# Rows instead of spread-out constants: gate bias, masks and own x in a one-layer audio trunk

### Which function is being tuned?

```python
mod = silu(c) @ ada_w + ada_b                    # sh1, sc1, gt1, sh2, sc2, gt2
h = rms_norm(x, norm_mix_g) * (1.0 + sc1) + sh1
x_rnn, g_rnn, x_pool, g_br = split(h @ w_in + b_in)
ya = rg_lru(causal_dwconv(x_rnn, conv_w, conv_b), ...) * gelu(g_rnn)
yb = multiscale_pool(x_pool, pool_w, pool_b, pool_scale)   # trailing means over 2, 4, 8, 16
gate_a, gate_b = split(sigmoid(g_br))
x = x + gt1 * ((gate_a * (ya @ proj_a) + gate_b * (yb @ proj_b)) @ w_out)
h = rms_norm(x, norm_ffn_g) * (1.0 + sc2) + sh2
u_act, u_lin = split(causal_dwconv(h @ w_up, ffn_conv_w, ffn_conv_b))
x = x + gt2 * ((silu(u_act) * u_lin) @ w_down)
return rms_norm(x, final_g)
```

### What does the change do?

The gate bias (4,096 values) and the masks and counts come as one row each, on one partition, and GpSimd's `partition_broadcast` spreads them to the partitions. The masks come in two parts: the recurrence's edge masks early, the pooling's masks and counts later, into space that the modulation's sums leave. The token mask becomes a column of the parameters. The own part of x is copied on the chip by GpSimd as each quarter of x arrives, ahead of VectorE's scaling in place. Around the residual's last block, its update and square move behind one more split of the next weights. At the end, the turn of the last but one block follows the last product, and the last turn is ahead of the sum of squares before it.

```diff
-    x_own_t = dram("x_own_t", [P, NT, EXT])
-    consts = dram("consts", [P, NCONST])
-    gate_bias = dram("gate_bias", [EXT, NT, 2 * P])
+    consts_early = dram("consts_early", [1, NEARLY])
+    consts_later = dram("consts_later", [1, NLATER])
+    gate_bias = dram("gate_bias", [1, NT, 2 * P])
...
-            sp.dma_start(const[:], consts).then_inc(consts_in, 16)
+            sp.dma_start(const[0:1], consts_early).then_inc(const_in, 16)
...
-                if key in (("gr", 3, 0), ("gr", 3, 2), ("gb", 0, 1), ("gb", 0, 3)):
-                    n = (("gr", 3, 0), ("gr", 3, 2), ("gb", 0, 1), ("gb", 0, 3)).index(key)
-                    sp.dma_start(gate_b_in[:, 4 * n:4 * n + 4], gate_bias[:, 4 * n:4 * n + 4]).then_inc(bias_in[n], 16)
+                if key == ("xp", 0, 2):
+                    sp.wait_ge(acc_summed, len(BLOCKS))
+                    sp.dma_start(const2[0:1], consts_later).then_inc(later_in, 16)
+                if key == ("gr", 3, 0):
+                    sp.dma_start(gate_b_in[0:1], gate_bias).then_inc(bias_in, 16)
...
-                if key == ("gb", 1, 0):
-
-                    sp.wait_ge(pooled_lo_made, len(WINDOWS))
-                    sp.dma_start(x_own[:], x_own_t).then_inc(x_own_in, 16)
...
+            for q in range(NQ):
+                qs = slice(q * QT, (q + 1) * QT)
+                pool.wait_ge(x_in[q], 16)
+                pool.tensor_copy(x_own[:, qs], xT[:, qs, E0:]).then_inc(x_kept, 1)
+            pool.wait_ge(const_in, 16)
+            pool.partition_broadcast(const[:], const[0:1]).then_inc(const_spread, 1)
             pool.wait_ge(h_lo_ready, NT)
             pool.memset(z[:, :, 0:PAD], 0.0).then_inc(pads_ready, 1)
+
+            pool.wait_ge(later_in, 16)
+            pool.partition_broadcast(const2[:], const2[0:1]).then_inc(later_spread, 1)
+            pool.wait_ge(bias_in, 16)
+            for n in range(NQ):
+                pool.partition_broadcast(gate_b_in[:, 4 * n:4 * n + 4], gate_b_in[0:1, 4 * n:4 * n + 4], channels=EXT
+                                         ).then_inc(bias_spread, 1)
...
-                    if k == (0 if chunk[0] == "end" or chunk in (("dn", GROUPS - 3), ("ua", 0)) else 1) and before in turn_at:
+                    if k == (chunk[1] // (NQ - 1) if chunk[0] == "end" else chunk not in (("dn", GROUPS - 3), ("ua", 0))) and before in turn_at:
                         turn(before)
...
+            turn(("end", NQ - 1))
             square_sums(NQ - 2)
-            turn(("end", NQ - 1))
             square_sums(NQ - 1)
...
-                    if chunk == ("ua", 0) and k == 2:
+                    if chunk == ("ua", 0) and k == 3:
                         after_turn(before)
                         load_root()
-                    if chunk == ("ul", 0) and k == 0:
+                    if chunk == ("ul", 0) and k == 1:
                         second_norm_root()
...
                 for t in tiles:
+                    v.wait_ge(x_kept, t // QT + 1)
                     v.tensor_tensor(xT[:, t], xT[:, t], rstd1, ALU.mult).then_inc(xn_ready, 1)
...
-                    v.wait_ge(x_own_in, 16)
+                    v.wait_ge(x_kept, NQ)
...
-                    if chunk == ("ua", 0) and k == 1:
+                    if chunk == ("ua", 0) and k == 2:
                         after_turn(before)
-                    if chunk == ("ua", 0) and k == 2:
+                    if chunk == ("ua", 0) and k == 3:
                         later(before)
```

More of the change, by code:

```diff
@@ L62 @@
          ("conv_b", NT), ("ba", NT), ("bx", NT), ("lam", NT), ("pool_b", PT), ("pool_s", PT), ("g_ffn", NT),
-         ("g_out", NT)]
+         ("g_out", NT), ("in_range", 1)]
 PARTS_FFN = [("ffn_w", FFN_TAPS * 2 * FT), ("ffn_b", 2 * FT)]
@@ L79 @@
 EDGES = CORES - 1
-MASK_AT, ROW_AT, EDGE_AT, FIRST_AT = 0, POOLED, POOLED + 1, POOLED + 1 + EDGES * (TAPS - 1)
-COUNT_AT = FIRST_AT + EDGES
+EDGE_AT, FIRST_AT = 0, EDGES * (TAPS - 1)
+NEARLY = FIRST_AT + EDGES
+MASK_AT, COUNT_AT = 0, POOLED
 OUTSIDE_AT = COUNT_AT + len(WINDOWS) * EXT
-NCONST = OUTSIDE_AT + FFN_TAPS - 1
+NLATER = OUTSIDE_AT + FFN_TAPS - 1
 SHIFTED = EXT + 1
@@ L336, in build @@
         o4 = max(o4, t)
-        x_own, t2 = at("x_own", [P, NT, EXT], F32, after_rows)
-        assert t2 <= after_rows + 4 * (5 * QT * OWN + EXT)
         conv_a, t2 = at("conv_a", [P, QT, OWN], F32, after_rows)
@@ L351, in build @@
         par, o = at("par", [P, NPAR], F32, o4)
-        const, o = at("const", [P, NCONST], F32, o)
+        x_own, o = at("x_own", [P, NT, EXT], F32, o)
+        const, o = at("const", [P, NEARLY], F32, o)
         mod, o = at("mod", [P, 6 * NT], F32, o)
@@ L365, in build @@
         h_rec, o = at("h_rec", [P, NT, EXT], F32, o)
[L366 to L369, removed]
+        tap_sum, t2 = at("tap_sum", [P, 2 * FT], F32, o)
+        tap_out, t2 = at("tap_out", [P, FFN_TAPS - 1, 2 * FT], F32, t2)
+        shift_b, t2 = at("shift_b", [P, QT], F32, t2)
+        shift_e, t2 = at("shift_e", [P, FFN_TAPS - 1, QT], F32, t2)
+        const2, t2 = at("const2", [P, NLATER], F32, t2)
+        assert t2 <= o + 4 * 2 * AC
         acc, o = at("acc", [P, 2, AC], F32, o)
@@ L415, in inv_count @@
         def inv_count(g):
-            return const[:, COUNT_AT + g * EXT:COUNT_AT + (g + 1) * EXT]
+            return const2[:, COUNT_AT + g * EXT:COUNT_AT + (g + 1) * EXT]
         def acc_bank(chunk):
@@ L486, in build @@
         hi_made, lo_made, unit_done = sem("hi_made"), sem("lo_made"), sem("unit_done")
-        params_in, consts_in, x_in = sem("params_in"), sem("consts_in"), [sem(f"x_in{q}") for q in range(NQ)]
-        x_own_in, bias_in, out_done = sem("x_own_in"), [sem(f"bias_in{n}") for n in range(NQ)], sem("out_done")
+        params_in, const_in, later_in, x_in = sem("params_in"), sem("const_in"), sem("later_in"), [sem(f"x_in{q}") for q in range(NQ)]
+        x_kept, bias_in, out_done = sem("x_kept"), sem("bias_in"), sem("out_done")
+        const_spread, later_spread, bias_spread = sem("const_spread"), sem("later_spread"), sem("bias_spread")
         const_ready, sig_c, cact_ready = sem("const_ready"), sem("sig_c"), sem("cact_ready")
@@ L1222, in mask_edges @@
             def mask_edges(h):
+                v.wait_ge(const_spread, 1)
                 v.wait_ge(z_made, 2 * (h + 1))
@@ L1281, in out_of_product @@
                         v.wait_ge(gate_made, i - 1)
-                    v.wait_ge(bias_in[n], 16)
+                    v.wait_ge(bias_spread, n + 1)
                     first = 4 * n + (2 if name == "gb" else 0)
@@ L1302, in shift_taps @@
                 tap = [col("ffn_w", t * 2 * FT, 2 * FT) for t in range(FFN_TAPS)]
-                outside = [const[:, OUTSIDE_AT + j:OUTSIDE_AT + j + 1] for j in range(FFN_TAPS - 1)]
+                outside = [const2[:, OUTSIDE_AT + j:OUTSIDE_AT + j + 1] for j in range(FFN_TAPS - 1)]
                 step(v.tensor_tensor(tap_sum[:], tap[0], tap[1], ALU.add))
@@ L1382, in windows @@
                 if j == 0:
-                    v.wait_ge(consts_in, 16)
+                    v.wait_ge(later_spread, 1)
                 v.wait_ge(xp_made, j + 1)
-                step(v.tensor_tensor(xp[:, ts], xp[:, ts], each(const[:, MASK_AT:MASK_AT + POOLED], QT), ALU.mult))
+                step(v.tensor_tensor(xp[:, ts], xp[:, ts], each(const2[:, MASK_AT:MASK_AT + POOLED], QT), ALU.mult))
                 for g in (2 * j, 2 * j + 1):
@@ L1426, in token_scale @@
                 step(v.reciprocal(token[0:EXT], token[0:EXT]))
-                v.tensor_tensor(token[0:EXT], token[0:EXT], const[0:EXT, ROW_AT:ROW_AT + 1], ALU.mult).then_inc(token_ready, 1)
+                v.tensor_tensor(token[0:EXT], token[0:EXT], par[0:EXT, PLACE["in_range"]:PLACE["in_range"] + 1], ALU.mult).then_inc(token_ready, 1)
             def add_down(n):
@@ L1606 @@
     shared = {
-        "params": np.ascontiguousarray(np.concatenate([by_tile(params[n]) for n, _ in PARTS], 1)),
         "params_ffn": np.ascontiguousarray(np.concatenate([by_tile(params[n]) for n, _ in PARTS_FFN], 1)),
         "gate_bias": np.ascontiguousarray(np.broadcast_to(
-            b_in0[gates_at:].reshape(2, NQ, 2, 2 * P).transpose(1, 0, 2, 3).reshape(1, NT, 2 * P), (EXT, NT, 2 * P))),
+            b_in0[gates_at:].reshape(2, NQ, 2, 2 * P).transpose(1, 0, 2, 3).reshape(1, NT, 2 * P), (1, NT, 2 * P))),
         "ada_w": np.ascontiguousarray(blocks(ada, slice(None), AC, AT)[BLOCKS]),
@@ L1632 @@
         pos = np.arange(start, end)
-        const = np.zeros((P, NCONST), np.float32)
-        const[:, MASK_AT:MASK_AT + POOLED] = pos[P0:] >= 0
+        const, const2 = np.zeros((1, NEARLY), np.float32), np.zeros((1, NLATER), np.float32)
+        const2[:, MASK_AT:MASK_AT + POOLED] = pos[P0:] >= 0
         edges = OWN * np.arange(1, CORES)
         const[:, EDGE_AT:FIRST_AT] = (pos[edges][:, None] + np.arange(1 - TAPS, 0) >= 0).reshape(-1)
-        const[:, FIRST_AT:COUNT_AT] = pos[edges] != 0
-        const[0:EXT, ROW_AT] = pos[E0:] >= 0
```

(11 more changed lines are left out.)

### What did one profiled run look like?

How to read it: one execution, slowest core, us unless ns; L and a number is a source line. 1 busy time by engine, 2 the same in 40 slices (tenths; PEclk the granted TensorE clock), 3 DMA queues, 4 the chain that set the end, 5 groups by cost and what they waited for, 6 DMA issues and landing times.

```text
span 1106.6 us, 11057 instructions; the slowest of 8 cores (1099.8 to 1106.6 us)
## 1 busy us (share of the span) xinstructions
PE 974.0 (88%) x4312; PEld 572.5 (52%) x4312; DVE 806.0 (73%) x847; ACT 588.5 (53%) x541; POOL 4.7 (0%) x16
## 2 busy tenths in 40 slices
PE   4549689999999779999899989999898889888996
PEld 1116367777777446565555545554454445444542
DVE  3455389788898879977878888796567656756862
ACT  2131346665566778675666667674435443544631
POOL 0000000000000000000000000000000000000001
PEclk9759699999999889889999999999998899988999
DMA  9999999999999999989999999999999999999995
GB/s 293 345 345 335 339 341 340 283 342 344 338 337 337 337 346 323 335 320 337 344 336 349 348 344 332 339 338 341 349 342 341 349 340 337 349 343 342 349 341 182
DMA packets 37728, 369.37 MB, mean 334 GB/s; under 512 B 4108, under 2 KB 6060, under 8 KB 7468
## 3 DMA queue, kind: packets, MB, share of 16 engines
q1 hardware_dynamic: 37388, 368.40, 97.3%
q10 hardware_dynamic: 288, 0.26, 0.1%
HBM read 368.12 MB, written 0.52 MB: 333 GB/s over the span
## 4 chain that ended last, share of the span: by engine, by line
PE 51%; DMA 30%; DVE 9%; ACT 6%; issue 2%; SPq 1%; DVEq 0%; ACTq 0%
DMA raw<-w_ua 11%; PE ps L604 9%; PE ps L605 9%; PE ps L606 9%; DVE w_lo L1170 7%; DMA raw<-ada_w 7%; PE ps L610 7%; PE ps L612 6%; PE ps L611 6%; ACT w_hi L875 4%; DMA raw<-w_gb 4%; DMA raw<-w_gr 3%; PE ps L629 3%; DMA raw<-w_dn 2%; DMA raw<-w_pb 1%
## 5 line engine op out<-in xcount | busy, mean ns | idle before, releaser
L1170 DVE TENSOR_TENSOR w_lo<-raw,w_hi 128x2048 fp32r<-128x2048 f32 (+1 forms) x209 | 464.6, 2246 | 110.0 <-ACT w_hi L875 108.7
L875 ACT ACTIVATE w_hi<-raw 128x2048 fp32r<-128x2048 f32 (+1 forms) x209 | 385.2, 1874 | 225.4 <-DMA raw<-w_ua 74.6
L605 PE MATMUL ps<-w_hi,h_hi 128*67 128x512 f32 (+2 forms) x704 | 286.7, 407 | 0.0
L606 PE MATMUL ps<-w_lo,h_hi 128*67 128x512 f32 (+2 forms) x704 | 286.2, 407 | 0.0
L604 PE MATMUL ps<-w_hi,h_hi 128*67 128x512 f32 (+1 forms) x480 | 197.0, 410 | 45.3 <-DVE w_lo L1170 45.2
L1184 DVE SCALAR_TENSOR_TENSOR acc<-raw,cact,acc 128x1024 f32<-128x1024 f32 x92 | 118.0, 1283 | 52.0 <-DMA raw<-ada_w 50.3
L606 PEld LDWEIGHTS ps<-w_lo,h_hi 128*67 128x67 f32 (+2 forms) x704 | 100.8, 143 | 69.8 <-issue 8.4
L605 PEld LDWEIGHTS ps<-w_hi,h_hi 128*67 128x67 f32 (+2 forms) x704 | 101.1, 144 | 63.2 <-issue 7.4
L604 PEld LDWEIGHTS ps<-w_hi,h_hi 128*67 128x67 f32 (+1 forms) x480 | 68.4, 142 | 103.7 <-DVE w_lo L1170 60.4
L610 PE MATMUL ps<-h_hi,w_lo 128*128 128x512 f32 x256 | 104.4, 408 | 8.5 <-DVE h_lo L1163 4.8
L604 PE MATMUL ps<-w_hi,h_lo 128*66 128x512 f32 (+1 forms) x224 | 92.8, 414 | 13.2 <-DVE w_lo L1170 13.2
(11 more groups left out here) (167 smaller groups left out, 781.3 us busy)
## 6 DMA issues: line engine op xcount, KB each, us to landing
raw<-ada_w SPq DMA_DIRECT2D x96, 1024.0 KB, 18.7
raw<-w_ua SPq DMA_DIRECT2D x22, 2048.0 KB, 13.5
raw<-w_ul SPq DMA_DIRECT2D x22, 2048.0 KB, 16.4
raw<-w_dn SPq DMA_DIRECT2D x18, 2048.0 KB, 12.9
raw<-w_x SPq DMA_DIRECT2D x16, 1024.0 KB, 17.1
raw<-w_gb SPq DMA_DIRECT2D x8, 2048.0 KB, 14.3
raw<-w_ga SPq DMA_DIRECT2D x8, 2048.0 KB, 15.0
raw<-w_pa SPq DMA_DIRECT2D x8, 2048.0 KB, 13.0
```

Of the source, the lines that this page charges most:

```text
L605: pe.matmul(out, a_hi, b_hi, start=False, stop=False)
L606: return pe.matmul(out, a_hi, b_lo, start=False, stop=stop)
L875: act.activation(hi, full, ACT.Copy).then_inc(hi_made, 1)
L1170: v.tensor_tensor(lo, full, hi.bitcast(F32), ALU.subtract).then_inc(lo_made, 1)
```

### What were the times without the change?

| | before |
|---|---|
| time, median of 3 runs | 1113.86 us (1112.56 to 1114.74) |
| the profiled execution's own time | 1108.46 us |
| span of its slowest core (all cores) | 1106.6 us (1099.8 to 1106.6) |
| TensorE busy | 974.0 us, 88% |
| VectorE busy | 806.0 us, 73% |
| ScalarE busy | 588.5 us, 53% |
| GpSimd busy | 4.7 us |
| read from HBM | 368.12 MB, 333 GB/s over the span |
| queue of the loads | 37388 packets, 97.3% of the 16 engines' time |
| granted TensorE clock, mean | 0.936 |

### What was predicted before the run?

The prediction took the kernel to be bound by the bytes it reads. Its terms, 5.2 + 0.3 + 0.5 = 6.0 us saved, gave 1107.9 us, with a range of 1104.5 to 1112.5 us.

### What happened to the run time?

The kernel needs nearly the same time, 0.34% more.

| | before | after |
|---|---|---|
| time, median of 21 runs each | 1111.67 us | 1114.90 us |
| ratio after / before | | 1.0034, 95% interval 1.0021 to 1.0048 |
| span of the profiled execution, slowest core | 1106.6 us | 1109.7 us |
| spans of its eight cores, mean | 1104.5 us | 1105.2 us |
| VectorE busy | 806.0 us | 809.9 us |

The change reads 1.79 MB less and is 3.8 us slower by the ratio (3.2 by the medians).

What follows compares the result with a forecast made beforehand.

Steps and rivals of the forecast that it cites:

- The loads bound the kernel, and VectorE has idle time in each stretch, so it can follow: Whole kernel: DMA busy at 343 GB/s from 736 to 1045 us; TensorE and VectorE can follow if weights come sooner.
- 1.8 MB less are 5.2 us: Gate bias, own x and mask loads: 1.815 MB taken out, at 343 GB/s worth 5.2 us of a full queue.
- the extra 1 us for short pieces: From 439 to 505 us: if the loads' short pieces partly cause the 329 GB/s rate, up to 1 us more returns.
- The waits for GpSimd end long before their use, so I count nothing: Masks and gate bias: their waits on GpSimd end long before use, so nothing was counted for them.
- The contrary case: Gate bias spreads, about 10 us: if VectorE stood still, splits come late, queue idles, 1118 us; slower had chance 0.06.
- One turn (the transposition of a block's rows on TensorE) less between the last products gains 0.5 us: Kernel's end: a turn of 1.10 us leaves the path between the last two products, its sum partly refilling the gap: 0.5 us.
- The order at the residual's last block gains 0.3 us: Residual's last block: next weights' splits go ahead of the update; at most 2 us to win in 71, counted as 0.3 us.

### Why was the prediction wrong?

The forecast was 1107.9 us, 6.0 below the 1113.9 of the kernel before, within 1104.5 to 1112.5, faster with 0.80. Measured side by side: 1114.9 us beside 1111.7, a ratio of 1.0034 (1.0021 to 1.0048): slower. Two steps failed: that the spreads on GpSimd cost nothing, and that the new order of the last turns gains.

**The main cause is the gate bias as a row with GpSimd's four spreads.** They run for 10 us in the pooling stage, and VectorE's operations beside them take longer: two splits 6.00 us instead of 4.49, the multiplication by the mask 1.46 instead of 0.49, a window sum 1.17 instead of 0.33. These are on the way to the next unit's low part, for which TensorE waits, and so to the release of the buffer in which the next load is to land; the queue of the loads then runs dry. From 475 to 500 us it was idle for 1.6 us before and for 7.5 us after (mean of eight cores). With the same spreads put into the kernel before, all its loads kept, the time went up by 0.45% (0.19 to 0.70). With the bias alone loaded again in four pieces and no spreads, the kernel after was level with the kernel before (ratio 0.9996, 0.9971 to 1.0021), so, beside the 1.0034 of the kernel after, the bias as a row costs 0.38%, some 4 us. **The second cause is the order of the last turns**: with it put back as well, the kernel was 0.26% faster than before (0.06 to 0.45). Taken together the two parts are worth 6.7 us (about 4 to 9).

Step by step:

- *The loads bound the kernel, and VectorE has idle time in each stretch, so it can follow.* The first half held: the DMA share is 1.00 from 736 to 1045 us before and after. The second was the false inference, and the main step that failed. VectorE was busy 59.7 of 72 us from 440 to 512 us, but its idle time lies in pauses in which it waits for ScalarE or TensorE; its own operations in the pooling chain stand one behind the other, and 3.3 us more there are 2.3 us more between two loads' issues than in the kernel before (26.9 instead of 24.6 us), and 3.5 more than in the kernel after without its spreads (23.4).
- *1.8 MB less are 5.2 us.* The bytes were saved (368.12 to 366.33 MB), but where they were saved, the queue soon waited for buffers to come free. Without the spreads and without the four bias loads it was still idle for 3.4 us from 475 to 500 us beside 1.6 us before: a part of the saved queue time is a hole even if nobody slows VectorE. Whether the extra 1 us for short pieces came back can't be read apart from this.
- *The waits for GpSimd end long before their use, so I count nothing.* True of the waits (the spreads end at 463.7 us, the first gate addition is at 499.5), and beside the point: the cost is what the spreads do to VectorE while they run. The contrary case named this mechanism, with VectorE standing still for 10 us, and priced it at 1118 us with 0.06 for slower; the stretch of 10 us was right (9.97), the slowing about a third of it, and its chance much too small.
- *One turn (the transposition of a block's rows on TensorE) less between the last products gains 0.5 us.* This failed in sign. ScalarE runs in order, and the square of the third block stands ahead of the last rows in its program; with the turn moved behind the product, the square waits for the turn and VectorE's update, and the rows wait for the square: on core 0 they start 2.29 us behind the last product's end, where it was 0.10. From the last product's end to the end of the span it is 12.4 us instead of 9.8. With 1.1 us of turn gone from between the products, that is a loss of 1.5 us. The kernel before with this order alone measured 0.25% slower, with an interval (-0.04 to 0.54) that does not exclude zero; the mean span of its cores rose by 1.7 us, give or take 1.5.
- *The order at the residual's last block gains 0.3 us.* Too small: from 665 to 736 us the queue's idle time (mean of eight cores) fell from 2.8 to 0.5 us, so up to 2.3 us. No run changed this order by itself.

The Trainium skill, SBUF — State Buffer, section "Who interferes with whom", says that a VectorE instruction with two SBUF inputs contends with a GpSimd instruction that reads SBUF, because its second input comes through the shared read interface. The trace agrees that such instructions are held up (1.46 instead of 0.49 us). The same section of the Trainium skill calls the shared port pair an exclusive lock. The trace shows no wait for a whole spread: the median spread took 2.78 us, and two splits, the multiplication and a sum ran beside four of them with 3.3 us of delay. How much is lost goes by the measurement.

What stays open: the kernel after without its spreads still measured 1.003 (1.0002 to 1.0058), where its smaller hole (3.4 us of idle queue instead of 7.5) would have it at or below 1; its profile has two cores that were some 20 us late at their first load of `w_ga`, with a granted clock of 0.81 from 200 to 300 us, and it adds other values to the gates. On another chip cores 0 to 3 of the same kernel took 1106.0 us beside 1109.0 before, the other way. So it is shown that the bias as a row costs time and that the spreads by themselves do; how the loss is shared between the spreads and the missing loads is sized by idle time only, not by time. TensorE's granted clock from 440 to 512 us was lower too, 0.88 beside 0.93; what that adds was not measured apart. And the mean core of the profiled executions lost 0.7 us where the timed runs, which go by the slowest core, lost 3.8. The profiled execution of the kernel after was the fastest of its 21, with a mean core of 1105.2 us beside 1108.0 in the runs that the ratio is from, and of the kernel before the spans of the cores are on record for its profiled execution alone, so the means over the runs can't be compared. In some runs of the kernel after two cores that are neighbours end at 1118 us beside 1102 to 1112 us of the rest. No experiment was made on these.

### What carries over to other kernels?

In this kernel a saved load is worth its bytes only if the buffers come free for the loads behind it; look at the chain from the engine that releases them, not at that engine's idle share. The spreads that were handed to GpSimd were not free for VectorE while they ran: put such work beside stretches in which VectorE's operations are off the chain, and price it by stretching what runs next to it (here 3.3 us in 10). Before an operation is moved behind another, read every engine's program for what stands behind its consumers: engines run in order, so a square that nobody needs yet can hold the one that ends the kernel.

### What did the runs show of the hardware?

A `partition_broadcast` of 1,024 float32 values to 66 partitions took 1.5 to 3.3 us on GpSimd (median 2.8), and a copy of 128x264 0.40 us. VectorE's operations with two inputs in SBUF were stretched while the broadcasts ran, short ones by 0.84 to 0.97 us each and splits of 2.28 us to at most 3.30 us, and were back at their old durations at once when GpSimd stopped. Behind a wait of TensorE of 4.18 us its granted clock was 0.50 (1.2 GHz) from 470 to 475 us, and in the last sums behind waits of 1.40 and 0.55 us too, where two of them took 1.22 us in place of 0.70.
